# A gather brings four choices of 32 tokens, and its weighted rows go to one 32-column strip of TensorE's array

## The diff under test

A slot now holds four choices of 32 tokens in place of one choice of 128 tokens: partitions 32k to 32k+31 hold choice k of the four for one group of 32 tokens, and slot j serves token group j % 4. The row indices and gates are regrouped for this by small TensorE matmuls (`pickc`), each token tile is laid out four times with 32 tokens repeated down the partitions (`copies`, `hrep`), and the diagonal becomes 128x32, so that the matmul fills 32 of the 128 output partitions. The matmul's `block_id` adds the four choices of a token. `h` and `gmod` become smaller and are shared by the token streams, with added waits; `add_to_x` works in place.

```diff
+STRIPS = 4
+SW = P // STRIPS
...
     def picks(t):
-        return [(f"pick{x}{k}", t // 4, t) for k in range(4) for x in "ab"]
+        return [(f"pick{x}{k}", t // 4, t) for k in range(4) for x in "abc"]
-    walk = mod_pairs(0, (0, 1)) + [("norm", 0, 0)] + mod_pairs(0, (2, 3)) + [("msum", 0, 3)] + mixer0(0) + picks(0)[:4] + [("begin", 0, 0)]
+    walk = mod_pairs(0, (0, 1)) + [("norm", 0, 0)] + mod_pairs(0, (2, 3)) + [("msum", 0, 3)] + mixer0(0) + [("copies", 0, 0)] + picks(0)[:6] + [("begin", 0, 0)]
...
             if at % E == 0:
+                if at not in (4 * E, 6 * E):
+                    walk.append(("copies", at // (4 * E), at // E))
                 walk.extend([("closes", at // E - 1, 0), ("closen", at // E - 1, 0)])
...
-    ... "picka": "DA1", "pickb": "D",
+    ... "picka": "DA1", "pickb": "D", "pickc": "PD1", "copies": "PA",
...
-        h = sb("h", [P, TILES, D])
+        h = sb("h", [P, NS, D])
+        hrep = sb("hrep", [P, STRIPS, D])
-        gmod = sb("gmod", [P, 2, D])
+        gmod = sb("gmod", [P, D])
-        diag = sb("diag", [P, NDIAG, P])
+        diag = sb("diag", [P, RING, SW])
...
                 def slot(q, j, first, last):
                     pe.wait_ge(diag_ready, q * RING + j + 1)
+                    lo = SW * (j % STRIPS)
                     for c in range(2):
-                        mm = pe.matmul(expert_sum[:, c * 512:(c + 1) * 512], diag[:, j % NDIAG, :],
+                        mm = pe.matmul(expert_sum[lo:lo + SW, c * 512:(c + 1) * 512], diag[:, j, :],
                                        ring[:, j, D + c * 512:D + (c + 1) * 512],
-                                       start=(first and j == 0), stop=(last and j == RING - 1))
+                                       start=(first and j < STRIPS), stop=(last and j >= RING - STRIPS), skip_group_check=True)
                     mm.then_inc(slots_free, 1)
...
+            def copies(st):
+                p = st[2]
+                for j in range(STRIPS):
+                    for c in range(2):
+                        n = J[st] + 2 * j + c
+                        open_bank(n)
+                        for k in range(STRIPS):
+                            mm = pe.matmul(bank(n)[SW * k:SW * (k + 1), :], ident[:, SW * j:SW * (j + 1)], h[:, p % 2, c * 512:(c + 1) * 512],
+                                           start=True, stop=True, skip_group_check=True)
+                        mm.then_inc(bank_full[n % NB], 1)
+
+            def pickc(st):
+                n = J[st]
+                open_bank(n)
+                pe.wait_ge(eg_ready, 4 * st[2] + part(st) + 1)
+                for j in range(STRIPS):
+                    for k in range(STRIPS):
+                        mm = pe.matmul(bank(n)[SW * k:SW * (k + 1), 16 * j:16 * j + 16].rearrange("p (e m) -> p e m", e=2), ident[:, SW * j:SW * (j + 1)],
+                                       eg[:, :, :].rearrange("p e (m k) -> p e m k", k=STRIPS)[:, :, :, k], start=True, stop=True, skip_group_check=True)
+                mm.then_inc(bank_full[n % NB], 1)
...
-                    act.activation(diag[:, j % NDIAG, :], ident, ACT.Copy, scale=wexp[:, b:b + 1]).then_inc(diag_ready, 1)
+                    act.activation(diag[:, j, :], block_id, ACT.Copy, scale=wexp[:, b:b + 1]).then_inc(diag_ready, 1)
...
+            def copies(st):
+                for j in range(STRIPS):
+                    for c in range(2):
+                        copy_out(J[st] + 2 * j + c, hrep[:, j, c * 512:(c + 1) * 512], bank(J[st] + 2 * j + c)[:, :])
...
-            def add_to_x(t, s, y, key):
-                do(dve.tensor_tensor(h[:, t, :], y, gmod[:, s, :], ALU.mult))
+            def add_to_x(t, y, key):
+                do(dve.tensor_tensor(y, y, gmod[:, :], ALU.mult))
+                do(dve.scalar_tensor_tensor(out=x[:, t, :], in0=x[:, t, :], scalar=ALPHA, in1=y, op0=ALU.mult, op1=ALU.add))
                 if key == "close":
                     dve.sem_inc(sum_taken, 1)
-                do(dve.scalar_tensor_tensor(out=x[:, t, :], in0=x[:, t, :], scalar=ALPHA, in1=h[:, t, :], op0=ALU.mult, op1=ALU.add))
...
+            def pickc(st):
+                p, quarter, n = st[2], part(st), J[st]
+                lo = (p % 2) * E + quarter * E // 4
+                if p >= 2:
+                    dve.wait_ge(slots_free, RING + (p - 1) * E)
+                    dve.wait_ge(idx_staged, (p - 1) * GPT)
+                job_done(dve, n)
+                for k, dst in enumerate((eid, gates)):
+                    ins = dve.tensor_copy(dst[:, lo:lo + E // 4].rearrange("p (m j) -> p m j", j=STRIPS),
+                                          bank(n)[:, 0:E // 2].rearrange("p (j e m) -> p e m j", j=STRIPS, e=2)[:, k])
+                    chains(ins) if k == 0 else do(ins)
+                dve.sem_inc(bank_drained[n % NB], 1)
+                dve.sem_inc(eid_ready, 1)
...
-                    dve.tensor_tensor_reduce(out=r, in0=r, in1=h[:, t, :], scale=1.0, scalar=0.0, op0=ALU.mult,
+                    dve.tensor_tensor_reduce(out=r, in0=r, in1=hrep[:, j % STRIPS, :], scale=1.0, scalar=0.0, op0=ALU.mult,
                                              op1=ALU.add, accum_out=dots[:, b:b + 1]).then_inc(dots_ready, 1)
...
                     for j in range(n % RING, n % RING + k):
-                        slot(q, q % 2, t, j)
+                        if q % GPT == 0 and j < STRIPS:
+                            job_drained(dve, J["copies", p // 4, p] + 2 * j + 1)
+                        slot(q, q % 2, j)
```

More of the change, by code:

```diff
@@ L48 @@
 GROUP = 1
-NDIAG = RING
 NW = 3
@@ L144, in first_gathers @@
         gathers(4)
-        spread(router(l, s)[8:] + picks(t)[4:], 40)
+        spread(router(l, s)[8:] + picks(t)[6:], 40)
         spread(picks(t + 1), 40)
     first_gathers(0, 0, 0)
-    spread(mixer0(1) + picks(2)[:4], 2 * E - 84 - 22)
+    spread(mixer0(1) + picks(2)[:6], 2 * E - 84 - 22)
     gathers(22)
@@ L160, in order @@
     walk += [("heads", 1, 1)] + parts("merge", 4, 1, 1) + norm("post", 1, 1) + norm("y", 1, 1) + router(1, 1)[:8]
-    walk += picks(4)[:4] + [("begin", 1, 0)]
+    walk += [("copies", 1, 4)] + picks(4)[:6] + [("begin", 1, 0)]
     first_gathers(1, 1, 4)
@@ L207, in needs @@
         return [(f"picka{part(st)}", l, s)]
+    if k == "pickc":
+        return [(f"pickb{part(st)}", l, s)]
     if k == "posts":
@@ L262, in check_picks @@
             at = st[1] + st[2]
-        elif kind(st[0]) == "pickb":
+        elif kind(st[0]) == "pickc":
             assert at <= max(st[2] // 4 * 4 * E, st[2] * E + part(st) * 4 * RING - 2 * RING + RING - 1), (st, at)
@@ L276, in plan @@
         k = kind(name)
-        count = {"mod": 1, "msum": 1, "xn": 2, "yn": 2, "kv": 2, "rope": 1 + s % 2, "chan": 2, "chanc": 2, "mg": 1, "r": 4, "sc": 4, "gatesum": 1, "turnsum": 1, "score": 2,
+        count = {"copies": 8, "pickc": 1, "mod": 1, "msum": 1, "xn": 2, "yn": 2, "kv": 2, "rope": 1 + s % 2, "chan": 2, "chanc": 2, "mg": 1, "r": 4, "sc": 4, "gatesum": 1, "turnsum": 1, "score": 2,
                  "head": 4, "heads": 4}.get(k, 2 if k in UNIT_STAGES else 0)
@@ L341, in build @@
         rstd = sb("rstd", [P, 20])
-        gates = sb("gates", [P, TILES * E])
-        eid = sb("eid", [P, TILES * E], U32)
+        gates = sb("gates", [P, 2 * E])
+        eid = sb("eid", [P, 2 * E], U32)
         rows_idx = sb("rows_idx", [P, 2, RING], U32)
@@ L407, in build @@
         left = cut(256)
+        eg = cut(E // 2).rearrange("p (k n) -> p k n", k=2)
         assert at <= AREA - 1408
@@ L426, in build, with normed, column_of @@
         STD = {"two": (0, 2), "one": (2, 3), "close": (3, 4), "rope": (8, 18)}
-        og = h[:, 0:2, :]
-        hh = h[:, 2:4, :]
+        og = hrep[:, 0:2, :]
+        hh = hrep[:, 2:4, :]
+        spare = {(0, 3): arena[:, 0:D], (1, 1): arena[:, AREA - 1408:AREA - 384]}
+        def normed(st):
+            return spare[st[1:]] if st[0] == "xn" and st[1:] in spare else h[:, st[2] % 2, :]
+        def column_of(q):
+            return (q // GPT % 2) * E + q % GPT * RING
+        block_id = con[:, C_BLK:C_BLK + SW]
         bank_full = [sem(f"bank_full{i}") for i in range(NB)]
@@ L452, in build @@
         scexp_ready = sem("scexp_ready")
+        eg_ready = sem("eg_ready")
         eid_ready = sem("eid_ready")
@@ L550, in mod @@
                         unit(a["w_mod"][1], i * UW)
+                    sp.wait_ge(lngb_used, 4)
+                    mod_row(0, 1, 5, gmod[:, :], "gmod")
                     sp.wait_ge(eid_ready, 16)
@@ L622, in merge @@
                     everywhere(a["ml_b_out"], rows[:, 0, :], "rows")
-                    mod_row(1, 1, 2, gmod[:, 0, :], "gmod")
-                    sp.wait_ge(lngb_used, 4)
+                    sp.wait_ge(lngb_used, 5)
+                    mod_row(1, 1, 2, gmod[:, :], "gmod")
                     everywhere(a["ln1_g"][1], lngb[:, 0, :], "lngb")
@@ L646, in ln2 @@
                     return
-                sp.wait_ge(lngb_used, (1 + 2 * s) if l == 0 else 5)
```

(50 more changed lines are left out.)

23 lines of the change are left out of this document (10 added, 13 removed), and 2 rows, old and new, of the table STEPS.

## What the kernel has to compute

```python
def block(xb):                                   # PEER_BLOCK tokens
    qh = (xb @ w_q).reshape(PEER_BLOCK, PEER_HEADS, 2, PEER_DK // 2)
    s1 = jnp.einsum('thd,hkd->thk', qh[:, :, 0], sub_k1).astype(jnp.float32)
    s2 = jnp.einsum('thd,hkd->thk', qh[:, :, 1], sub_k2).astype(jnp.float32)
    v1, i1 = lax.top_k(s1, PEER_TOPK)
    v2, i2 = lax.top_k(s2, PEER_TOPK)
    ...                                          # the best 16 of the 256 sums, per head
    eid = jnp.take_along_axis(cid, pos, axis=-1)
    g = jax.nn.softmax(sc, axis=-1)
    act = jax.nn.gelu(jnp.einsum('thed,td->the', u_tab[eid], xb).astype(jnp.float32), approximate=False)
    return jnp.einsum('the,thed->td', (g * act).astype(xb.dtype), v_tab[eid])
```

## Where the time went without the edit

| | before |
|---|---|
| time, median of 3 runs | 2895.99 us |
| the profiled execution's time | 2889.99 us |
| its span in the profile | 2888.1 us |
| TensorE matmul busy | 2243.1 us (78%) |
| VectorE busy | 1704.3 us (59%) |
| ScalarE busy | 952.0 us (33%) |
| GpSimd busy | 1005.7 us (35%) |
| moved by DMA | 957.29 MB, mean 331 GB/s |
| share of the chain: gathers / `expert_sum` L854 / `bank` L723 | 16% / 12% / 11% |

### Profiler output for the unedited kernel

One profiled execution on the slowest core, in us unless ns is written; L12 is line 12 of the kernel. 1 busy time (PEld: TensorE's weight loads), 2 busy tenths in 40 slices (PEclk: granted clock), 3 DMA queues, 4 the chain that ended last, 5 costly groups with the idle time before them and its releaser, 6 DMA issues.

```text
span 2888.1 us, 26622 instructions
## 1 busy us (share of the span) xinstructions
PE 2243.1 (78%) x6928; PEld 1161.7 (40%) x6928; DVE 1704.3 (59%) x4313; ACT 952.0 (33%) x2754; POOL 1005.7 (35%) x772
## 2 busy tenths in 40 slices
PE   5765597788688887887888789968855977878886
PEld 3524453355234453443322244436643633222222
DVE  1654569846676657679544454444446698455555
ACT  1111134442454334344333333322101344333333
POOL 0000134433233334444434334510001444666664
PEclk7767799899899899999999999979877999999999
DMA  6344399989788989999999999942333999999997
GB/s 237 144 161 153 122 425 409 416 338 350 269 316 352 362 308 384 408 413 405 422 427 426 427 418 425 425 198 85 117 109 143 405 385 415 423 427 427 428 427 328
DMA packets 137170, 957.29 MB, mean 331 GB/s; under 512 B 17097, under 2 KB 17609, under 8 KB 23249
## 3 DMA queue, kind: packets, MB, share of 16 engines
q0 software_dynamic: 110592, 805.36, 68.0%
q1 hardware_dynamic: 26464, 150.61, 13.9%
HBM read 954.76 MB, written 1.15 MB: 331 GB/s over the span
## 4 chain that ended last, share of the span: by engine, by line
PE 24%; DMA 16%; DVE 14%; issue 5%; POOL 5%; ACT 3%; POOLq 0%; DVEq 0%; ACTq 0%; SPq 0%
DMA ring<-in_uv,rows_idx 16%; PE expert_sum L854 12%; PE bank L723 11%; POOL ring L699 5%; DVE ring L1465 4%; ACT diag L1041 1%; DVE stats L1150 1%; DVE arena L1436 1%; PE bank L731 1%; DVE arena L1439 1%; DVE arena L1441 1%; ACT wexp L1038 1%; ACT L952 0%; DMA rows<-mod_d 0%; ACT gel L1036 0%
## 5 line engine op out<-in xcount | busy, mean ns | idle before, releaser
L854 PE MATMUL expert_sum<-ring,diag 128*128 128x512 f32 x3072 | 1498.2, 632 | 441.5 <-ACT diag L1041 425.5
L699 POOL DMA_INDIRECT ring<-in_uv,rows_idx x768 | 1005.5, 1309 | 1853.8 <-PE expert_sum L854 801.1
L1465 DVE CUSTOM_DVE_ANT_0 ring<-ring,h 128x1024 f32<-128x1024 f32 x768 | 924.4, 1223 | 582.9 <-DMA ring<-in_uv,rows_idx 573.6
L854 PEld LDWEIGHTS expert_sum<-ring,diag 128*128 128x128 f32 x3072 | 576.1, 198 | 1324.9 <-ACT diag L1041 716.1
L1036 ACT ACTIVATE gel<-dots 128x1 f32<-128x1 f32 x768 | 154.3, 201 | 1118.8 <-DVE dots L1465 1118.1
L1041 ACT ACTIVATE diag<-con,wexp 128x128 f32<-128x128 f32 x768 | 308.3, 401 | 25.1
L723 PE MATMUL bank<-ht,w 128*128 128x256 f32 x1216 | 277.0, 388 | 4.2 <-issue 1.9
L723 PEld LDWEIGHTS bank<-ht,w 128*128 128x128 f32 x1216 | 236.2, 195 | 48.3 <-issue 16.2
L1038 ACT ACTIVATE wexp<-gel,gates 128x1 f32<-128x1 f32 x768 | 226.1, 294 | 43.0
L723 PE MATMUL bank<-w,ht 128*128 128x256 f32 x960 | 212.7, 382 | 2.6 <-ACT ht L1015 1.5
L723 PEld LDWEIGHTS bank<-w,ht 128*128 128x128 f32 x960 | 184.0, 192 | 34.6 <-issue 9.9
(11 more groups left out here) (153 smaller groups left out, 1291.0 us busy)
## 6 DMA issues: line engine op xcount, KB each, us to landing
w<-in_w_mod SPq DMA_DIRECT2D x48, 1024.0 KB, 8.7
w<-in_w_q SPq DMA_DIRECT2D x24, 1024.0 KB, 4.9
w<-in_ml_w_in SPq DMA_DIRECT2D x18, 1024.0 KB, 5.5
w<-in_ab_w_in SPq DMA_DIRECT2D x14, 1024.0 KB, 5.5
ring<-in_uv,rows_idx POOLq DMA_INDIRECT x768, 11.9
w<-in_ab_w_out SPq DMA_DIRECT2D x8, 1024.0 KB, 6.5
rows<-mod_d SPq DMA_DIRECT2D x14, 512.0 KB, 6.0
w<-in_ml_w_out SPq DMA_DIRECT2D x4, 1024.0 KB, 4.9
```

What stands on the lines that cost most here:

```text
L699: pool.indirect_dma_start(out=ring[:, j % RING, :], out_offset=None, in_=a[f"uv{l}"][:, :], in_offset=bass.IndirectOffsetOnAxis(ap=rows_id ...
L854: mm = pe.matmul(expert_sum[:, c * 512:(c + 1) * 512], diag[:, j % NDIAG, :], ring[:, j, D + c * 512:D + (c + 1) * 512], start=(first and ...
L1465: dve.tensor_tensor_reduce(out=r, in0=r, in1=h[:, t, :], scale=1.0, scalar=0.0, op0=ALU.mult, op1=ALU.add, accum_out=dots[:, b:b + 1]).the ...
```

## Forecast, written ahead of the run

Gathers bound the kernel where DMA engines are full; where slots alternate with stages, they wait for TensorE to free slots. Sum: 2896 - 63 (overlap 55, diagonal 8) + 32 (copies 12, regrouping 10 and 10) = 2865 us, range 2795 to 2925.

## Measured

Slower: a run takes 0.54% more time than it did.

| | before | after |
|---|---|---|
| time, median of 7 runs each | 2891.97 us | 2908.96 us |
| ratio after/before, 95% interval | | 1.0054 (1.0040 to 1.0067) |
| the profiled execution's time | | 2908.5 us |
| its span | | 2906.5 us |

The account below looks back on a forecast made before the run.

Parts of the forecast that it names:

- The gathers set the pace wherever the DMA engines are full: From 1340 to 1800 us gathers move 423 to 424 GB/s at share 1.01; nothing to be won there.
- Slots in different strips overlap, and save 55 us, the smaller diagonal 8.: At 540 to 1120 and 2180 to 2400 us, following slots' expert matmuls overlap: 55 us; smaller diagonal some 8 us.
- 70 to 150 us forecast: TensorE time saved by 120 slots that follow another, at 0.6 to 1.3 us each.
- about half on the chain: Of the 70 to 150 us of TensorE saved, about half shortens the run, taken as 55 us.
- The second layer's mixed stretch: 2180 to 2400 us, where slots alternate with stages; counted among the 800 us where the change can act.
- VectorE's 1.31 us for a slot: VectorE delivers a slot each 1.31 us, so a following slot saves 0.6 to 1.3 us.
- The copies cost 12 us.: Six times 64 passes, about 11 us of TensorE each; two or three delay first dots by 5 us: 12 us.
- The regrouping costs 10 us before first gathers and 10 us for the rest.: VectorE waits for TensorE: 2.5 us for each of four before a first gather, 10 us; the rest 10 us.
- The prediction's way to slower: Twenty regroupings wait 4 us each, overlap saves only 15 us: 2965 us at worst; chance of slower 0.21.
- the strips' term: Overlapping expert matmuls in mixed stretches, 55 us, with the smaller diagonal's 8 us: -63 in the sum.

## Review

### Why the prediction was wrong

The change was forecast to win 31 us and lost 17.0. The main cause of the loss is a side effect: the change's resized buffers moved the gather ring to 128 bytes past a multiple of 256 bytes, and that cost 20.6 us. With an unused buffer of 896 bytes that moves the ring (and the scratch buffer behind it) back and nothing else changed, the kernel took 2888.4 us in place of 2909.0, 0.18% faster than before (ratio 0.9982, 0.9973 to 0.9992). A shift of 128 bytes put alone into the kernel before took 2910.0 us against 2894.1, and one of 256 bytes 2891.6. The larger miss of the sum is another one: the strips with the smaller diagonal were to save 63 us and saved 31.8. The regrouping then takes most of that back, 20.9 us.

Point by point, the prediction being 2865 us (2795 to 2925), faster:

- "The gathers set the pace wherever the DMA engines are full, and there a slot still brings the same 128 rows of 8 KB, so nothing is to be won." Right that nothing was won, but this step failed: it took the full stretches as unchanged, and they became slower. The packets there went from 309.1 to 313.8 ns, 1.5% more, at the same share of 1.01, and the rate from 427 to 422 GB/s. Priced at 0, it measured 20.6 us. That the ring moves could have been read from the kernel, where the resized buffers are allocated ahead of it; what the move costs stood in no row of the kernel before.
- The Trainium skill, on the page "DMA: Bandwidth & Descriptors", section "How a descriptor splits into AXI transactions", says that a descriptor is cut at 256-byte addresses and that one which begins between them spends extra beats on what it fetches unused. By its rule a row of 8192 bytes that begins 128 past such an address takes 260 beats of 32 bytes where 256 would do, an estimate of 1.6% more. The page tells it for reads; here it is the landing side that was moved. The trace agrees in size: 313.8/309.1 is 1.5% more at 128 bytes past, and none with the ring moved by 256. That extra beats are the reason is not shown by a run.
- "Slots in different strips overlap, and save 55 us, the smaller diagonal 8." The mechanism was right: at a granted clock of 1.00, four slots that had taken TensorE 6.87 us took 2.67 after; two slots after an idle stretch took 4.76 us (clock 0.50) where they had taken 6.37 (0.58). The saving of TensorE was sized right as well, 70 to 150 us forecast: with the strips alone put into the kernel before, which leaves three quarters of each slot's tokens out of the sum, the expert matmuls of slots 64 to 224 and 512 to 576, where slots alternate with stages, were busy 116 us less. The step that failed is "about half on the chain": that kernel took 31.8 us less, about a quarter of the saving and not a half, and this with the smaller diagonal in it, which was not measured by itself. The rest became waiting: the expert matmuls' waits for their diagonals grew from 425.5 to 638.3 us. In its profiled execution all of the gain came in the first layer, before slot 224. The second layer's mixed stretch, which the prediction counted too, gained nothing, though TensorE was busy 29.4 us less there; its slots already came each 2.55 to 2.88 us, near the 2.47 of a full stretch. A small misreading stands beside it: VectorE's 1.31 us for a slot adds two durations that overlap in the trace, where slots that follow each other begin 1.15 us apart.
- The Trainium skill, "TensorE: Matmul & The Clock Gate", Part 3, says that small matmuls placed in different 32-column tiles of the array run at the same time, and gives 2.38 times the speed for three with 32 output partitions and 512 columns. The trace agrees that they overlap: the sixteen passes of four slots ran 2.6 times as fast, 6.87 us before and 2.67 after.
- "The copies cost 12 us." Put beside the strips into the kernel before, they cost 1.2 us, within the noise. They do delay a tile's first dot product by 4.1 us and stop the gather issues for 10.4, but the gathers already in flight keep the DMA engines busy that long (share 1.01, 426 GB/s during the stop).
- "The regrouping costs 10 us before first gathers and 10 us for the rest." 20 us was forecast. Taking it out of the changed kernel, with the order of rows held as it was before the change, saved 20.9 us (2904.5 to 2883.6). The split was off: the starts are about 2 us each, and most of it lies in and right behind the three stretches where a next tile is picked between slots, 4 to 7 us in each and 9 more behind the second. The prediction's way to slower asked for waits of 40 to 80 us and only 15 us from the overlap; both were too dark. The kernel did end slower, by a cost of another kind.
- The sum by measurement: -31.8 for the strips, +1.2 for the copies, +20.6 for the address, +20.9 for the regrouping is +10.9 us; measured were +17.0, forecast -31. So of the 48 us between forecast and result 31 are the strips' term, 21 the address, less 11 for the copies, 1 the regrouping and 6 not settled. The single-tile `gmod`, the smaller `h` with its waits and the new order of rows are candidates; the last measured 4.5 us less when undone, with overlapping intervals. Costs were also measured on different kernels, and the kernel with both the ring in place and no regrouping wait was not tried.

That neighbouring choices lie badly in the memory was the first explanation, and it fell: with the old order of rows the packets stayed at 313.8 ns.

### What to carry to other kernels

When a DMA-bound kernel's buffers are resized, look at where its landing buffer now begins: 128 bytes past a multiple of 256 cost 1.5% of every 8 KB row here, more than the change was worth, and an unused buffer of 896 bytes undid it. The sign is a full DMA share with fewer GB/s; whenever a stretch that a change does not touch gets slower, compare the packets' length before any other theory. Ask also of a saving on one engine what the next wait behind it is: here about a quarter of TensorE's 116 us reached the time. And a round trip to another in-order engine costs little by its own work (2 us here) but is paid each time it stands between slots, while a longer stop at a tile's end is free as long as transfers in flight cover it.

### What the runs showed of the hardware

- The DMA engines' time for a landing row of 8 KB depends on the start address in the partition: 309.0 to 309.1 ns at multiples of 256 bytes (in this kernel at multiples of 1024 and at one of 256 that is none of 512), 313.6 to 313.8 ns at 128 bytes past, in ten kernels without exception. At multiples of 256 nearly every packet takes 309 ns; at 128 bytes past they spread from 309 to 322.
- With the strips TensorE's granted clock is lower. Over the whole execution it was 0.91 before and 0.88 with the strips put alone into that kernel. From 540 to 720 us it was 0.92 before and 0.88 after, with TensorE busy 132.97 us in place of 151.80. A slot that comes alone after idle time (4.4 us here) ran at the lower level: four passes in 3.4 us from 2347.9 us on, in a stretch of granted clock 0.53, that is near 1.2 GHz. Low stretches after idle time are there in the kernel before too, as the 0.58 around 1005 us.

```profile
2347.90:2351.30 3.40, 3.40 (x4) 0.50 (x4) 3.06 (x15) 3.29 (x6) 0.00 (x0) 0.53 1.02 424
```

- The gathers in flight cover a stop of their issue of 10.4 us: with the copies added to the strips, slots 672 and 704 begin no later than without them.
